# A ninth 2 MB weight buffer in the expert stage, and loop bodies of three jobs

### What does this kernel compute?

```python
D_MODEL = 1024; SEQ = 256; N_EXPERTS = 32; TOP_K = 4; D_EXPERT = D_MODEL
# per layer: x += mixer(x); x += cross_attention(x, mem); x += moe_ffn(rms_norm(x))
def moe_ffn(h, w_router, b_router, w_gate_up, b_gate_up, w_down, b_down):
    ht = h.reshape(B * T, D)
    logits = ht @ w_router + b_router
    top_val, top_idx = lax.top_k(logits, TOP_K)
    top_w = jax.nn.softmax(top_val, axis=-1)
    combine = jnp.sum(one_hot(top_idx, N_EXPERTS) * top_w[..., None], axis=1)
    y = jnp.zeros_like(ht)
    for e in range(N_EXPERTS):
        gu = ht @ w_gate_up[e] + b_gate_up[e]            # w_gate_up: 32 x 1024 x 2048 f32
        gate = jnp.minimum(gu[:, :D_EXPERT], SWIGLU_LIMIT)
        up = jnp.clip(gu[:, D_EXPERT:], -SWIGLU_LIMIT, SWIGLU_LIMIT)
        act = (up + 1.0) * (gate * jax.nn.sigmoid(SWIGLU_ALPHA * gate))
        y = y + combine[:, e:e + 1] * (act @ w_down[e] + b_down[e])   # w_down: 32 x 1024 x 1024 f32
    return y.reshape(B, T, D)
```

### What was edited?

The arrays `hT` (transposed rows) and `mixT` (transposed mixed heads) become two halves of one allocation `rowsT`, which serves as the ninth buffer once `lg1`, the second router product, is done. The bias rows of a job, which lay in `mixT`, go to the memory of `lmask`. Twelve fills over nine buffers repeat after three jobs (four turns of the ring), so the loops of all engines hold three jobs; 16 jobs are five such cycles and one job more.

```diff
-RING = 8
+RING = 9
-        hT = sb("hT", [P, KD, T])
-        mixT = sb("mixT", [P, KD, T])
+        rowsT = sb("rowsT", [P, 4096])
+        hT = cut(rowsT, 0, KD, T)
+        mixT = cut(rowsT, 2048, KD, T)
-        bgu = mixT[:, 0:2, :].rearrange("p a t -> p (a t)")
+        bgu = lmask[:, 0:4, :].rearrange("p a t -> p (a t)")
         def slot(s):
             if s < OWN:
                 return ring[:, s * SLOT:(s + 1) * SLOT]
-            return (early, kvx)[s - OWN][:, :]
+            return (early, kvx, rowsT)[s - OWN][:, :]
-        TURNS = 2 * JOB_FILLS // RING
+        CYCLE = 3
+        TURNS = CYCLE * JOB_FILLS // RING
...
-            for m, name in ((6, "vx3"), (2, "qx3"), (7, f"xO{XH - 1}"), (0, "xo1"), (1, "xo3")):
+            for m, name in ((6, "vx3"), (2, "qx3"), (7, f"xO{XH - 1}"), (0, "xo1"), (1, "xo3"), (8, "lg1")):
                 sp.wait_ge(*full_of(name))
...
             for m in range(RING, JOB_FILLS):
                 expert_fill(0, 0, m, 0)
-            job(0, 1, 1)
-            with sp.Fori(1, PAIRS // 2) as i:
-                for p in range(2):
-                    job(i, p, 2 * i + p)
+            for p in range(1, CYCLE):
+                job(0, p, p)
+            with sp.Fori(1, PAIRS // CYCLE) as i:
+                for p in range(CYCLE):
+                    job(i, p, CYCLE * i + p)
+            job(PAIRS // CYCLE, 0, PAIRS - 1)
...
         # TensorE; ScalarE and VectorE alike
             def job(i, p, first=False, last=False):
-                j = 2 * i + p
+                j = CYCLE * i + p
             def jobs(i0, i1):
                 with pe.Fori(i0, i1) as i:
-                    job(i, 1)
+                    for p in range(1, CYCLE):
+                        job(i, p)
                     job(i + 1, 0)
             job(0, 0, first=True)
-            jobs(0, PAIRS // 2 - 1)
+            jobs(0, PAIRS // CYCLE - 1)
+            for p in range(1, CYCLE):
+                job(PAIRS // CYCLE - 1, p)
             pe.wait_ge(s_flag, 1)
...
             with pe.Else():
-                job(PAIRS // 2 - 1, 1, last=True)
+                job(PAIRS // CYCLE, 0, last=True)
```

More of the change, by code:

```diff
@@ L448, in job @@
             def job(i, p, pair):
-                sp.wait_ge(j_bias, 2 * i + p)
+                sp.wait_ge(j_bias, CYCLE * i + p)
                 job_bias(bgu, b_gate_up[0, bass.ds(2 * pair, 2), :])
@@ L510, in _ @@
             with sp.If(more > 0):
[L511 to L514, removed]
+                for r in range(1, ROUNDS):
+                    with sp.Fori(0, PAIRS // CYCLE) as i:
+                        for c in range(CYCLE):
+                            cycles, p = divmod(PAIRS * r + c, CYCLE)
+                            job(i + cycles, p, CYCLE * i + c)
+                    cycles, p = divmod(PAIRS * r + PAIRS - 1, CYCLE)
+                    job(cycles, p, PAIRS - 1)
                 store(ROUNDS * PAIRS)
@@ L829, in _ @@
             with act.If(more > 0):
-                jobs(PAIRS // 2 - 1, ROUNDS * PAIRS // 2 - 1)
-                job(ROUNDS * PAIRS // 2 - 1, 1)
+                job(PAIRS // CYCLE, 0)
+                jobs(PAIRS // CYCLE, ROUNDS * PAIRS // CYCLE - 1)
+                for p in range(1, CYCLE):
+                    job(ROUNDS * PAIRS // CYCLE - 1, p)
+                job(ROUNDS * PAIRS // CYCLE, 0)
             with act.Else():
-                job(PAIRS // 2 - 1, 1)
+                job(PAIRS // CYCLE, 0)
         @block.vector
@@ L1271, in _ @@
             with dve.If(more > 0):
-                jobs(PAIRS // 2 - 1, ROUNDS * PAIRS // 2 - 1)
-                job(ROUNDS * PAIRS // 2 - 1, 1, last=True)
+                job(PAIRS // CYCLE, 0)
+                jobs(PAIRS // CYCLE, ROUNDS * PAIRS // CYCLE - 1)
+                for p in range(1, CYCLE):
+                    job(ROUNDS * PAIRS // CYCLE - 1, p)
+                job(ROUNDS * PAIRS // CYCLE, 0, last=True)
             with dve.Else():
-                job(PAIRS // 2 - 1, 1, last=True)
+                job(PAIRS // CYCLE, 0, last=True)
         @block.tensor
```

### Where does the old version spend its time?

The page is one execution under the profiler, slowest core; times in us unless marked ns, Lnnn a source line. Parts: engine busy times, 40 slices in busy tenths (PEclk is TensorE's granted clock), DMA queues, the critical chain, the costliest instruction groups (busy, mean ns, idle before and its releaser), DMA issues.

```text
span 1336.7 us, 14459 instructions
## 1 busy us (share of the span) xinstructions
PE 1237.9 (93%) x5818; PEld 628.4 (47%) x5818; DVE 348.6 (26%) x683; ACT 157.8 (12%) x292; POOL 29.9 (2%) x60
## 2 busy tenths in 40 slices
PE   8999989999999999989899898989889898988988
PEld 7688688548653443434334242433334243433423
DVE  2657673220242230311203030220303032120303
ACT  3243221011310000100000010000000010000001
POOL 4000030000000000000000000000000000000000
PEclk8999999999979999999999999999999999999989
DMA  7313430153746999999999999999999999999994
GB/s 244 141 64 126 126 127 1 39 215 124 275 170 266 429 426 427 426 429 428 428 430 426 429 427 429 428 428 429 426 429 428 429 429 428 428 428 429 427 426 204
DMA packets 54003, 442.61 MB, mean 331 GB/s; under 512 B 10800, under 2 KB 10800, under 8 KB 29392
## 3 DMA queue, kind: packets, MB, share of 16 engines
q1 hardware_dynamic: 50928, 442.04, 79.7%
q10 hardware_dynamic: 3040, 0.08, 0.1%
HBM read 441.06 MB, written 1.05 MB: 331 GB/s over the span
## 4 chain that ended last, share of the span: by engine, by line
PE 65%; DMA 29%; ACT 2%; DVE 1%; issue 1%; SPq 0%; ACTq 0%; DVEq 0%
PE ps L1846 17%; DMA ring<-in_w_gate_up_dram 14%; DMA kvx<-in_w_gate_up_dram 14%; PE ps L1802 12%; PE ps L1301 9%; PE ps L1754 5%; PE ps L1761 4%; PE ps L1308 4%; PE ps L1542 2%; PE ps L1593 2%; ACT work L810 1%; PE ps L1507 1%; PE ps L1829 1%; PE ps L1518 1%; PE ps L1644 1%
## 5 line engine op out<-in xcount | busy, mean ns | idle before, releaser
L1802 PE MATMUL ps<-ring,work 128*64 128x512 f32 x1536 | 356.6, 620 | 45.5 <-DMA ring<-in_w_gate_up_dram 45.5
L1802 PEld LDWEIGHTS ps<-ring,work 128*64 128x64 f32 x1536 | 116.0, 142 | 284.5 <-issue 261.1
L1846 PE MATMUL ps<-ring,work 128*64 128x512 f32 x768 | 170.1, 595 | 14.5 <-ACT work L810 14.5
L1235 DVE TENSOR_SCALAR work<-ps 128x512 f32<-128x512 f32 x32 | 22.1, 692 | 590.1 <-PE ps L1802 590.1
L1802 PE MATMUL ps<-early,work 128*64 128x512 f32 x256 | 112.8, 593 | 15.9 <-DMA kvx<-in_w_gate_up_dram 15.9
L1802 PE MATMUL ps<-kvx,work 128*64 128x512 f32 x256 | 113.1, 595 | 0.0
L1846 PEld LDWEIGHTS ps<-ring,work 128*64 128x64 f32 x768 | 59.1, 137 | 108.4 <-issue 98.3
L1301 PE MATMUL ps<-hT,ring 128*128 128x256 f32 x416 | 93.8, 388 | 1.5 <-DVE hT L870 1.5
L1301 PEld LDWEIGHTS ps<-hT,ring 128*128 128x128 f32 x416 | 80.8, 195 | 13.9 <-issue 2.7
L807 ACT ACTIVATE work<-work 128x512 f32<-128x512 f32 x32 | 20.2, 630 | 548.8 <-DVE work L1235 548.8
L1802 PEld LDWEIGHTS ps<-early,work 128*64 128x64 f32 x256 | 34.0, 137 | 87.5 <-issue 87.5
(11 more groups left out here) (297 smaller groups left out, 1059.0 us busy)
## 6 DMA issues: line engine op xcount, KB each, us to landing
ring<-in_w_gate_up_dram SPq DMA_DIRECT2D x96, 2048.0 KB, 27.1
ring<-in_w_down_dram SPq DMA_DIRECT2D x48, 2048.0 KB, 27.0
early<-in_w_gate_up_dram SPq DMA_DIRECT2D x16, 2048.0 KB, 23.4
kvx<-in_w_gate_up_dram SPq DMA_DIRECT2D x16, 2048.0 KB, 27.8
early<-in_w_down_dram SPq DMA_DIRECT2D x8, 2048.0 KB, 26.9
kvx<-in_w_down_dram SPq DMA_DIRECT2D x8, 2048.0 KB, 31.3
ring<-in_w_in_dram SPq DMA_DIRECT2D x7, 2048.0 KB, 7.9
ring<-in_w_xkv_dram SPq DMA_DIRECT2D x4, 2048.0 KB, 10.0
```

What stands on the lines that cost most here:

```text
L1235: V.tensor_scalar(gS[:, a, :], ps[a][:, :], LIMIT, None, ALU.min).then_inc(j_g, 1)
L1802: ins = M.matmul(ps[b][r, :], hgT[:, k, r], w[a][:, kk, WIDE * b:WIDE * b + WIDE], start=False, stop=(k == KD - 1))
L1846: ins = M.matmul(ps[4 + b][r, :], actT[:, k, r], w[a][:, kk, WIDE * b:WIDE * b + WIDE], start=(k == 0), stop=(k == KF - 1))
```

### How fast was the old version?

| | |
|---|---|
| time, median of 3 runs | 1339.02 us (1337.2 to 1341.06) |
| profiled execution | 1338.44 us, span 1336.7 us |
| TensorE matmul busy | 1237.9 us, 93% |
| mean granted TensorE clock | 0.975 |
| transfers | 442.61 MB, mean 331 GB/s |
| chain that ended last | TensorE 65%, transfers 29%, ScalarE 2%, VectorE 1% |

### Faster or slower?

The edit hardly moved the run time (-0.34%).

The kernel with the ninth buffer takes 1334.21 us (median of 20 runs, 1330.54 to 1337.5), the kernel before 1338.45 us (20 runs taken beside it, 1334.71 to 1341.82). The ratio is 0.9966, with a 95% interval of 0.9956 to 0.9976: faster by 4.2 us between the medians, and by 3.2 to 5.9 us by the interval.

The account below looks back on a forecast made before the run. Expert-weight transfers were taken to bound the kernel from the first expert job to the end. One fill moved earlier gave 1339.0 - 4.9 = 1334.1 us; the prediction was 1334.2 us, between 1331.5 and 1338.5.

Parts of the forecast that it names:

- The bound: From the first expert job to the end: expert-weight transfers bind, 192 fills of 2.097 MB at 4.9 us each, 428 GB/s.
- 16 full queues: Middle of the expert stage: the 16 queues are fully busy and move 428 GB/s.
- The mechanism: Before the first job frees a buffer: the ninth fill, issued at 394.4 us, lands in the 0 GB/s hole.
- under 10 us: Ninth buffer's first fill, after the router product: time it takes in an empty queue.
- The size: Transfer queue after the early ninth fill: one fill less to move, 4.9 us saved.
- What keeps the gain: End of the kernel: the piece after the last awaited landing doesn't change and moves forward as a whole.
- the last chain: Last job: hangs on a transfer landing at 1302.38 us, then TensorE work, 14.02 us of down products among it.
- The loop bodies: Expert loops of three jobs: longer bodies and moved bias rows cost nothing on the path.
- slack: Each expert job: TensorE and the issuing engine have spare time, TensorE some 6 us a job.
- the strongest danger: Three-job loops: code fetched again each turn, or late at the last job, stalls TensorE beyond 6 us; slower: 0.07.
- the price put on the danger: Code fetched again: 2 us in each of the turns and 3 us at the end, about 1344 us.

### Why was the prediction right?

**The bound.** The forecast took the transfers as the bound of the expert stage, at 4.9 us for a 2 MB fill (2.097 MB / 428 GB/s), though TensorE is busy for 93% of the span. That holds. With six, eight or nine buffers the rate in the middle was 428 GB/s, and with one fill of each two jobs cut to 16 KB, seven in all, the kernel took 1310.64 us instead of 1337.95 us. (It spoke of 16 full queues; the profile shows one queue, which keeps 16 transfer engines busy.) The Trainium skill ("DMA: Bandwidth & Descriptors", Where 436 GB/s comes from) puts the ceiling of the 16 ports at 435.2 GB/s and names about 358 GB/s as what the memory side allows per core; here a core working alone held 427 to 428 GB/s for the 880 us from 420 to 1300 us, so the first figure fits and the second does not bind.

**The mechanism.** It said that the gain is one fill of 2 MB, 4.9 us of transfer, moved into the stretch in which all buffers were full and the transfers stood still. This is the main cause of the 4.2 us, and it is shown: with nine buffers and three-job bodies kept, but the first fill of the ninth buffer held back until the first job had freed a buffer, the kernel took 1337.82 us against 1337.95 us before (ratio 0.9992), and with the early fill 1334.21 us against 1338.45 us (ratio 0.9966). The trace has that fill from 390.9 us on, landing after 7.7 us (the forecast had under 10 us), in a stretch in which all but nothing moved before (13 GB/s from 390 to 395 us, none to 400 us).

**The size.** One fill was put at 4.9 us. Measured were 4.2 us between the medians, 5.4 us in the expert stage of the profiled pair, 4.4 us between the early and the late fill, and 5.0 us per fill between six and nine buffers. The forecast time, 1334.2 us, is the one measured, and that closeness is luck: single runs spread over 7 us, and the forecast started from 1339.0 us (three runs) where 20 runs gave 1338.45 us, and took off 4.9 us where the medians differ by 4.2 us; the two misses cancel.

**What keeps the gain.** The forecast followed the last chain back to a landing and said that all behind it moves forward as a whole. The part behind the last wait is 34.2 us long before and after.

**The loop bodies.** Nine buffers need loops whose body holds three jobs instead of two. The forecast said that these cost nothing on the path, since TensorE and the issuing engine have slack, and named as the strongest danger that their code is brought in again in each turn. With three jobs this didn't happen: no code moved from 657 to 893 us, and the kernel with three-job bodies and the ninth fill held back is level with the one before. Some more code came in around the loop (15 packets on one instruction queue from 420 to 1300 us against 8 before), without a cost that the times show. But the danger was only one job away: eight buffers with bodies of four jobs took 1342.31 us against 1337.95 us, with ten 16 KB packets of code in each turn; of these 4.4 us the profile shows 2.0 us in the expert stage, where the code takes its share of the transfer engines. The reason given was incomplete: slack of TensorE doesn't cover code that comes through the very engines that bind. The slack itself was also put too high, at some 6 us a job. TensorE waited for transfers 61.4 us in all, 4.4 us in each of the 14 jobs from the third on. And the price put on the danger, about 1344 us, is 1 us short of its own terms: four turns at 2 us and 3 us at the end make 1345 us.

### What carries over to other kernels?

Where transfers run at their full rate to the end, one more buffer was worth the fills that it let into an empty stretch ahead of that and no more, here one fill of 4.9 us, though 16 jobs followed (measured with six, eight and nine buffers); look for a stretch with 0 GB/s and for the moment when the memory of the new buffer has had its last reader. A chain that closes over a transfer of 27 us from issue to landing doesn't mean that this latency sets the pace: see whether the rate is at its ceiling, for then the time to land is a queue that grows with each buffer (17.4, 27.1 and 31.9 us here). When the number of buffers forces longer loop bodies, look at the instruction queues of the profile in the middle of the loop, for code that is brought in again shares the engines with the weights.

### What did the runs show of the hardware that was not expected?

- Bodies of two or three jobs ran with no code transfer from 657 to 893 us; bodies of four brought in 10 packets, 0.16 MB, in that stretch on one instruction queue and 2 small ones on another, and the kernel was slower by 0.17 to 0.43%.
- A transfer of 16 KB to one partition, in the place of one of 2 MB over 128 partitions, freed only 4.1 of 4.9 us per turn, while the rate stayed at 428 GB/s.
- Almost the same code ahead of the first expert job ended its first quarter anywhere from 409.68 us (one fill per turn cut) to 413.70 us (bodies of four) in six profiles. Nearly the whole of it goes back to the granted TensorE clock at the start. The clock is at its full 2.4 GHz from 0 to 10 us and again from 30 to 40 us; the mean from 10 to 30 us was 0.91 in the kernels with one fill cut and with nine buffers, 0.83 in the kernel before and in the one with the late fill, and 0.74 in those with six buffers and with bodies of four. The second product of 64 matmuls starts at 37.4 and 37.6, 39.0 and 39.3, 40.9 and 41.2 us in that order, and the pairs keep this distance up to the first job. It goes with the execution and not with the change, as each of the three pairs has one kernel with the moved arrays and three-job bodies and one without them; why the clock differs isn't shown. Such a difference has to be subtracted before two traces are compared.
